# Products of constants in the planned gaps of TensorE, in a four-layer hybrid decoder trunk

### What does this kernel compute?

```python
for layer in range(DEPTH):                       # DEPTH = 4
    h = rmsnorm(x, norm_w[layer])
    if layer % 2 == 0:
        proj = h @ w_in                          # 1024 -> 4224
        y_a = a_b * short_conv(a_c * a_h) * silu(a_z)
        # S = S * decay + (S @ -kk) (kk*a)^T + v k^T ;  y = S @ r, token by token, 8 heads of 64
        y_b = (groupnorm(wkv7_scan(...)) + bonus) * silu(b_z)
        out = concat(y_a, y_b) @ w_out           # 1024 -> 1024
    else:
        proj = h @ w_in                          # 1024 -> 2560
        y_c = pool_mix(p) @ pool_w * pool_scale * silu(c_z)
        y_d = u * (masked spatial_w @ layernorm(v) + spatial_b) * silu(d_z)
        out = concat(y_c, y_d) @ w_out
    x = x + out
y = rmsnorm(x, final_norm_w)
```

### What does the change do?

When a step with TensorE work is put in the plan, `keep` first looks at the time for which the plan has TensorE idle in front of it, and at the planned work of TensorE (weighted by `SHARE`) in the 3.4 us in front of that step. Where the weighted work is under 2.2 us, products of constants (ones times identity, 128x128) are put in at the start of the gap, as many as are missing and fit the gap at 0.08 us each, at least 3. They are written to the next free bank of the ring, or, while a chain is running, to columns of py that the chain's last chunk starts anew later. The model's clock for TensorE is moved on within the gap.

```diff
--- before.py
+++ after.py
@@ -306,6 +306,12 @@
 LOAD = 14.0
 
 
+
+STRETCH, BUSY = 3.4, 2.2
+SHARE = dict([(k, 0.45) for k in ("wt", "wa", "wn", "wr")] + [(k, 0.3) for k in ("cx", "cu", "ch", "cy", "sx1", "sx2", "sx3", "sx4")])
+KEEP, KEPT = 0.08, 0.055
+
+
 class Plan:
 
 
@@ -327,6 +333,9 @@
         self.tables = LN_EXP
         self.since = self.called = 0.0
         self.claims = 0
+        self.array = []
+        self.left = {}
+        self.chaining = False
 
     def turn(self, name):
         self.turns[name] = self.turns.get(name, -1) + 1
@@ -348,9 +357,15 @@
     def leave(self, *banks):
 
         self.open_banks += [b[0] for b in banks]
+        self.left.update((b[0], max(self.at["A"], self.at["V"])) for b in banks)
 
     def step(self, k, since=0.0, small=False, **kw):
 
+        work = sum(w for way in WAYS.get(k, ()) for x, w in way if x == "P") * (0.3 if small else 1)
+        if work:
+            self.keep(since + HOP)
+            at = max(since + HOP, self.at["P"])
+            self.array.append((at, at + work, SHARE.get(k, 0.92)))
         kw["k"] = k
         kw["i"] = len(self.steps)
         self.steps.append(kw)
@@ -367,6 +382,25 @@
         t = max(ends)
         kw["t"] = t
         return kw
+
+    def keep(self, until):
+
+
+        at = self.at["P"]
+        lo = until - STRETCH
+        busy = sum(max(0.0, b - max(a, lo)) * share for a, b, share in self.array[-60:])
+        n = min(int((BUSY - busy) / KEPT), int((until - at) / KEEP))
+        if n < 3:
+            return
+        if self.chaining:
+            bank = None
+        elif self.open_banks and self.left.get(self.open_banks[0], 0.0) <= at:
+            bank = (self.open_banks[0], self.turns.get(self.open_banks[0], -1) + 1)
+        else:
+            return
+        self.steps.append(dict(k="keep", i=len(self.steps), n=n, ps=bank))
+        self.at["P"] += n * KEEP
+        self.array.append((at, at + n * KEEP, KEPT / KEEP))
 
     def want(self, L, *runs):
 
@@ -736,6 +770,7 @@
         if c == 0 and w["nth"]:
             yield from until(P, lambda: P.did("e0", w["nth"] - 1))
         P.step("cy", P.since, **kw)
+        P.chaining = not lastc
         yield P.called
     if it["closes"] and h == it["nh"] - 1:
         P.step("cclose", it=it)
@@ -1033,6 +1068,11 @@
             pe.wait_ge(prior(s["ps"]) if k == 0 else None, ("cb",), ("sq",) + s["b"])
             mm(M.ps[s["ps"][0]][:, 0:n], lhsT=M.onesb, rhs=M.b[k % 2][:, 0:n], start=k == 0, stop=k == 7).then_inc(
                 *B.on("pe_norm", over(s["b"]), ("ps",) + s["ps"] if k == 7 else None))
+        elif k_ == "keep":
+            pe.wait_ge(("cb",), prior(s["ps"]) if s["ps"] else None)
+            out = M.ps[s["ps"][0]][:, 0:128] if s["ps"] else M.ps["py"].rearrange("p (q c t) -> p q c t", q=2, t=CH)[:, :, 3, :]
+            for _ in range(s["n"]):
+                mm(out, lhsT=M.onesb, rhs=M.identb if s["ps"] else M.identb.rearrange("p (q t) -> p q t", q=2), start=True, stop=True)
         elif k_ == "lora":
             tb = s["tb"]
             pe.wait_ge(("hT", s["L"], tb), prior(s["ps"]))
```

### Where does the old version spend its time?

One profiled execution on the slowest core, in us unless ns is written; L12 is line 12 of the kernel. 1 busy time (PEld: TensorE's weight loads), 2 busy tenths in 40 slices (PEclk: granted clock), 3 DMA queues, 4 the chain that ended last, 5 costly groups with the idle time before them and its releaser, 6 DMA issues.

```text
span 2520.5 us, 57218 instructions; the slowest of 8 cores (2490.5 to 2520.5 us)
## 1 busy us (share of the span) xinstructions
PE 1813.2 (72%) x20264; PEld 985.8 (39%) x20264; DVE 1348.3 (53%) x2669; ACT 1257.3 (50%) x2597; POOL 355.7 (14%) x466
## 2 busy tenths in 40 slices
PE   1477777767777649878677777776767764887787
PEld 0134444444444424433333444443444343343343
DVE  1356565546555426656455656555555542575555
ACT  2566565646565515642246655474655552365223
POOL 0022222222122100000001212222122211000000
PEclk9587888868888669989888888787877886899898
DMA  7100000200001254434451000020000013543505
GB/s 166 42 18 19 2 2 14 40 27 18 2 2 21 42 154 148 128 46 41 81 179 28 19 2 2 4 51 26 2 19 2 2 29 88 193 134 71 63 21 201
DMA packets 80231, 135.42 MB, mean 54 GB/s; under 512 B 23504, under 2 KB 35024, under 8 KB 76368
## 3 DMA queue, kind: packets, MB, share of 16 engines
q1 hardware_dynamic: 73904, 94.79, 12.2%
q0 software_dynamic: 6048, 36.98, 9.4%
HBM read 126.69 MB, written 42.04 MB: 67 GB/s over the span
## 4 chain that ended last, share of the span: by engine, by line
PE 46%; ACT 16%; DVE 15%; issue 11%; DMA 9%; SPq 2%; DVEq 0%; ACTq 0%; POOL 0%; POOLq 0%
PE p L1018 30%; DMA spool_s<-spool 3%; ACT L1315 3%; DVE hT L1622 3%; ACT work L1341 3%; PE p L1272 2%; PE p L1107 2%; DMA opool<-work 2%; DMA work<-xd 2%; PE p L1118 1%; SPq L2064 1%; ACT work L1435 1%; ACT work L1444 1%; ACT work L1331 1%; PE p L1244 1%
## 5 line engine op out<-in xcount | busy, mean ns | idle before, releaser
L1018 PE MATMUL p<-hT,ws 128*128 128x512 bf16 (+2 forms) x4176 | 908.1, 379 | 137.7 <-DVE work L1592 22.8
L1018 PEld LDWEIGHTS p<-hT,ws 128*128 128x128 bf16 x4176 | 407.9, 109 | 551.6 <-issue 276.8
L1315 ACT ACT_TABLE_LOAD x195 | 250.2, 1283 | 4.6 <-PEq L2135 1.1
L1352 ACT ACTIVATE work<-work 128x512 bf16<-128x512 f32 (+1 forms) x200 | 106.8, 560 | 210.7 <-DVE work L1631 134.3
L1018 PE MATMUL p<-yTa,ws 128*128 128x512 bf16 (+1 forms) x640 | 153.5, 365 | 17.1 <-DVE work L1631 13.1
L1631 DVE TENSOR_TENSOR work<-work,p 128x512 f32<-128x512 f32 (+1 forms) x160 | 92.2, 603 | 116.2 <-PE p L1018 61.9
L1018 PE MATMUL p<-yTb,ws 128*128 128x512 bf16 (+1 forms) x640 | 151.5, 361 | 0.0
L2010 POOL TENSOR_TENSOR Hp<-Hsum,eend 128x128 f32<-128x128 f32 x128 | 64.7, 506 | 567.9 <-DVE Hsum L1753 561.8
L1753 DVE TENSOR_TENSOR Hsum<-Hp,px 128x128 f32<-128x128 f32 x128 | 36.4, 285 | 201.5 <-PE px L1162 175.0
L1331 ACT ACTIVATE work<-p,prm 128x512 f32<-128x512 f32 (+1 forms) x130 | 81.6, 628 | 123.8 <-PE p L1018 108.5
L1435 ACT CAST work<-p 128x512 bf16<-128x512 f32 x168 | 96.5, 576 | 70.0 <-PE p L1107 69.5
(11 more groups left out here) (184 smaller groups left out, 3454.9 us busy)
## 6 DMA issues: line engine op xcount, KB each, us to landing
xd<-work SPq DMA_DIRECT2D x96, 256.0 KB, 2.3
work<-xd SPq DMA_DIRECT2D x12, 2048.0 KB, 11.3
work<-xT SPq DMA_DIRECT2D x8, 2048.0 KB, 13.2
ws<-w_even POOLq DMA_DIRECT2D x14, 1024.0 KB, 9.1
ws<-w_odd POOLq DMA_DIRECT2D x14, 1024.0 KB, 11.4
yT<-work SPq DMA_DIRECT2D x32, 256.0 KB, 2.2
ws<-w_even POOLq DMA_DIRECT2D x8, 768.0 KB, 8.2
Hs<-swkv SPq DMA_DIRECT2D x8, 512.0 KB, 4.0
```

What stands on the lines that cost most here:

```text
L1018: ins = mm(M.ps[ps[0]][:, cols], lhsT=M.WS[slot[0]][:, w0 + k * 128:w0 + (k + 1) * 128], rhs=src(k, sl), start=k == 0, stop=k == 7)
L1315: e.add_instruction(mybir.InstLoadActFuncSet(name=M.nc.get_next_instruction_name(), engine=mybir.EngineType.Activation, act_func_set_id=fu ...
L1352: A(out=M.b[k % 2][:, 0:n], in_=M.xb[tb % 2][:, k, 0:n], func=AF.Square).then_inc(*B.on("act_norm", ("sq",) + s["b"]))
```

### How long did it take before?

| what | value |
|---|---|
| median of 3 runs (lowest to highest) | 2538.09 us (2527.21 to 2608.18) |
| profiled execution, its own time | 2521.5 us |
| profiled execution, span of the slowest core (7) | 2520.5 us |
| spans of all cores | 2490.5 to 2520.5 us |
| TensorE (PE): busy, products | 1813.2 us (72%), 20264 |
| VectorE (DVE) / ScalarE (ACT) / GpSimd (POOL) busy | 53% / 50% / 14% |
| chain of waits by engine | PE 46%, ACT 16%, DVE 15%, issue 11%, DMA 9% |
| granted TensorE clock, mean of core 7 | 0.835 |

### What happened to the run time?

Change in run time: -1.5%.

| what | before | after |
|---|---|---|
| time, median of 4 runs (lowest to highest) | 2535.88 us (2527.21 to 2608.18) | 2493.13 us (2487.77 to 2495.62) |
| ratio after to before, 95% interval | | 0.9852 (0.9811 to 0.9892) |
| profiled execution, its own time | 2521.5 us | 2487.77 us |
| span of the slowest core (7) | 2520.5 us | 2486.7 us |
| granted clock of core 7 | 0.835 | 0.893 |

A forecast was written before the change was run, and what follows sets the result against it. The prediction took TensorE, 46% of the chain of waits and a third of the span at half clock, as what filler could speed. 80 us won less 35 us cost is 45 us: 2538 to 2493 us, range 2420 to 2560 us.

The forecast's parts named there:

- about 830 us at half clock: TensorE over the whole span: granted clock averages 0.835, so a third of the span is at half clock, behind idleness.
- The gain, forecast as 80 us: TensorE's part of the chain, 1,160 us: a clock never falling returns 14%, 160 us; half taken as won.
- The cost, forecast as 35 us: Filler takes a third of TensorE's 707 us idle time, 235 us; 15% of it falls on the path.
- The chances: Whole kernel: faster by over 2% 0.42, within 2% 0.38, slower by over 2% 0.20.
- long gaps: Start and layer borders: at most 40 products, only at a gap's beginning, so these still cool; no separate size.
- The rival: Plan's gaps miss real ones: half of 235 us added, only 50 us won, 2606 us; slower by over 2% 0.20.

### Why was the prediction right?

**The main cause.** The change is faster because the products of constants (the filler) hold TensorE's clock at full speed for more of the time: the mean granted clock of core 7 rose from 0.835 to 0.893, TensorE's own work shrank by 80 us (1813.2 to 1732.8), and the kernel ended 38 us sooner (27 to 48; ratio 0.9852). With 8 columns in each filler product in place of 128, in the same places and with the same weight loads, the clock was 0.845 and 0.846 on the two cores that had only the levels 1.00 and 0.50 (the other six also stood at 0.81 for a while), against 0.835 to 0.844 before, and the ratio was 0.9993 (0.9951 to 1.0035).

**What bounds the kernel.** The prediction said that TensorE spends about 830 us at half clock and that the low level follows idle stretches. That held: the mean clock of 0.835 means (1 - 0.835) x 2 x 2520.5 = 832 us, and 0.893 means 532 us after the change. So 36% of the time at half clock is gone. The Trainium skill says in "TensorE: Matmul & The Clock Gate", section "Part 1: The HAM clock gate (the "warmup" mystery)", that half rate is the default and activity releases it; the trace agrees, with 0.50 from the end of a wait of 1.94 us on and 1.00 once work had followed.

**The gain, forecast as 80 us.** The prediction priced a clock that never falls at 160 us on the path and took half of it. With 36% of the half-clock time gone the same price gives 58 us. The runs give about the same from the other side, as an estimate: the net 38 us (27 to 48), and 19 us (8 to 29) that 203 us of filler with 8 columns cost where it hardly changed the clock, are 57 us. So the share won was about a third and not half. The mechanism was right and this term was too large by some 20 us.

**The cost, forecast as 35 us.** The amount of filler was forecast as 235 us and is 246 us. That 15% of it would fall on the path was the guess: filler with 8 columns and twice the products, 203 us of it, cost 19 us, 9% of its length (4 to 14%), and 119 us, with the products not doubled, cost nothing that could be measured. This term was too large as well, by some 15 us, and the two errors nearly cancel: 80 - 35 = 45 us were forecast, 38 us by the ratio and 43 us by the medians were measured. The forecast of 2493 us met the measured 2493.13 us that closely by this luck, not by the precision of its terms. The chances fit less well: the largest, 0.42, stood on a gain of over 2%, while the forecast itself was a gain of 1.8% (45 of 2538 us) and the measured one is 1.5%.

**Where.** The prediction said that long gaps, above all the start and the layer borders, would still cool. The start did warm up, from 0.76 to 0.89, for 34 us of filler, and gave only 4 us of core 7's span; the border behind the first even layer stayed cool (882 to 945 us, 0.63 before and 0.77 after); 26 us came from the even layers. There the filler between the steps of the serial recurrence brings most: with that part alone (36% of the products) the ratio was 0.9866 (0.979 to 0.9942), with the other part alone 0.9933 (0.9894 to 0.9973). The prediction had treated all filler alike, and all time at half clock as worth the same: the other part alone took more of that time away (173 us of 815, mean of eight cores, against 152), but only some 4 us of the even layers, against 26. One place in the trace shows how the chain's part works: the clock still falls behind a wait of 1.94 us, but filler in the next gaps brings it back after some 4 us in place of 10, and sixteen 128x256 products behind them went from 3.60 to 1.92 us. Why the other part adds so little on top of it stays open.

**The rival.** The strongest way to a slower kernel was that filler misses the real gaps and adds half of its length to the path, 118 us. The filler of 203 us with 8 columns bounds that: with the clock hardly changed, its cost was 8 to 29 us. In the recurrence the plan's gaps are near enough to the chip's: the three waits between the chain's steps shrank by 57 us (109.4 to 52.6) because filler stands in them; with the filler left out of the chain they held 105.0 us.

### What carries over to other kernels?

Price the half clock before filling gaps: the time of a group of products at full clock against what it took, times TensorE's share of the path, gives what there is to win, and of the time at half clock a filler may remove only a part (36% here). Then try first the gaps of the chain that the time hangs on; here filler in 87 gaps of the recurrence brought, as far as the runs can tell, what filler in all 216 did, and the mean clock did not show it (0.862 to 0.872 against 0.893 to 0.900). To tell a clock effect from an effect of order, run the same filler with few columns, and look at the clock of every core before comparing.

### What did the runs show of the hardware?

- The clock fell without a long wait of TensorE: in the kernel before it went from 1.00 to 0.50 about 663 us into the span; in the 5 us ahead of that the longest wait was 1.94 us, and TensorE was busy for 1.67 us.
- The clock stayed low under many weight loads: with 3,235 extra loads of 128x128 weights, 8 columns behind each, it was 0.845 and 0.846 on the two cores that had only the levels 1.00 and 0.50, and with 6,470 it was 0.841 to 0.847 on the six such cores, where before had 0.835 to 0.844. With 128 columns behind each of the 3,235 it was 0.893 to 0.900.
- Dense work on all eight cores ran at the full clock: in the kernel after, from 945 to 1008 us, TensorE is busy 59.5 of 63 us on core 7, and from 950 to 1000 us the granted clock of the eight cores is 0.97 to 1.00, core 7 among them.
- A third level, 0.81, stands in the records of other executions: with 8 columns on cores 0 to 5 (0.79 to 0.81 from 140 to 180 us), with twice the products of 8 columns on cores 2 and 3, with the ring's filler alone on cores 6 and 7 towards the end. There core 7 starts four 128x512 products every 1.05 us (2440.59 to 2441.64), in the dense stretch of after every 0.86 us (955.46 to 956.32), and its last layer took 257 us in place of 244. What sets this level off is not shown. Core 7 in the dense stretch of after, then near the end of the run with the ring's filler alone:

```profile
945.00:1008.00 63.00, 59.49 (x292) 27.16 (x289) 47.19 (x96) 39.20 (x88) 0.00 (x0) 1.00 0.47 161
...
955.46 1.03 PE L1053 MATMUL p<-yTa,ws 128*128 128x512 bf16 x4
956.32 1.03 PE L1053 MATMUL p<-yTb,ws 128*128 128x512 bf16 x4
```

```profile
2430.00:2510.00 80.00, 79.56 (x346) 35.07 (x345) 37.83 (x59) 25.31 (x43) 0.00 (x0) 0.81 0.39 139
...
2440.59 1.22 PE L1053 MATMUL p<-yTa,ws 128*128 128x512 bf16 x4
2441.64 1.22 PE L1053 MATMUL p<-yTb,ws 128*128 128x512 bf16 x4
```

The Trainium skill says in "TensorE: Matmul & The Clock Gate", section "Seeing it yourself", that dense products on three or more cores of a die take the whole die to 13/16 of the clock. The level agrees (0.81, and 1.05 / 0.86 = 1.22 in time). The condition does not: with all eight cores dense no core of after had it, and with the ring's filler alone two cores of a die had it and the other two did not; the measurement decides for this kernel.
